# A hybrid attention and SSM decoder layer: z-projection issued one step earlier, PSUM banks handed out anew

### What is the reference?

```python
q, k, v, u = split_projection(rmsnorm(y, mix_norm), w_in)
# A: banded attention in blocks of 128, with sinks and a relative bias
logits = jnp.where(valid, q @ k.T * HEAD_DIM ** -0.5 + rel_bias, NEG_INF)
p = sink_probs(logits, sinks)
attn = p @ v
# B: complex diagonal SSM over u, 32 groups of 16 channels, 64 states each
lam_bar = jnp.exp(lam * dt)
bu = einsum('blgc,gpc->blgp', u, b_bar);  bu[:, 0] += lam_bar * x0
xs = associative_scan(combine, (lam_bar, bu), axis=1)
y = gelu(real(einsum('gcp,blgp->blgc', c_mat, xs)) + d_skip * u)
ssm = y * sigmoid(y @ w_glu + b_glu)
y_p = y_p + concat([attn, ssm]) @ w_out
```

### What was edited?

The function `ssm_pair` is split into pads, z, main and sample parts, and the loop calls them in another order: z of step i+1 is issued behind the main part of step i and ahead of attention block i+1; BzPad of the next group is filled before that group's first z, and so ahead of the y-projection. z still uses banks 4 and 5. All scores use bank 0, attention's output and denominator banks 1 and 2, the sample part bank 3, and y banks 6 and 7 in turn. The sample z now waits in every step for the last reader of the sample bank.

```diff
@@ attn_block
-                    bk = pcnt[0] % 2
+                    bk = 0
...
-            ob, db = 2, 3
+            ob, db = 1, 2
@@ the loop
+        if do_ssm:
+            self.ssm_pads_bz(0)
+            self.ssm_pads_cp(0)
+            self.ssm_tables(0)
+            self.ssm_z(0)
         for i_ in range(16):
             attn_block(i_)
             if do_ssm:
-                self.ssm_pair(i_)
+                kt_, pl_ = i_ // 4, i_ % 4
+                self.ssm_main(i_)
+                if pl_ == 3:
+                    self.ssm_sample(kt_)
+                    if kt_ < 3:
+                        self.ssm_pads_bz(kt_ + 1)
+                if i_ < 15:
+                    self.ssm_z(i_ + 1)
+                if pl_ == 3:
+                    self.ssm_y(kt_)
+                    if kt_ < 3:
+                        self.ssm_pads_cp(kt_ + 1)
@@ ssm_z (the z part of ssm_pair)
+    def ssm_z(self, pr):
...
                     waits=([S['t_bz'], self.ps_rd[ZB[r]]] + [self.tok_u[(kt, ti)] for ti in range(5)]) if s_ == 0 else [],
                     signal=(s_ == 3))
-        zs = self.ps[7]
+        zs = self.ps[3]
...
-                    waits=[self.ps_rd[7]] if (s_ == 0 and r == 0 and pl == 0) else [], signal=(s_ == 3))
+                    waits=[self.ps_rd[3], S['zs_rd']] if (s_ == 0 and r == 0) else [], signal=(s_ == 3))
@@ ssm_y
-        ys = self.ps[7]
+        ys = self.ps[3]
...
-            yb = (6, 4, 5, 6)[3 - l]
+            yb = (6, 7, 6, 7)[3 - l]
```

More of the change, by code:

```diff
@@ L1049, in ssm_begin @@
         self.S = dict(t_j=t_j, tz=tz, ph_rd=None, dve=None, pool=tz[-1], dm_done=[[None], [None]], tab={}, dmc=None, dmp=None,
-                      pad_bz_rd=None, pad_cp_rd=None, xb_rd=None, zs_rd=None, gel=None, pend=[], xf_rd=None)
+                      pad_bz_rd=None, pad_cp_rd=None, tz_tok={}, xb_rd=None, zs_rd=None, gel=None, pend=[], xf_rd=None)
         self.ssm_tok = {}
@@ L1069, in ssm_tables, with ssm_pads_bz @@
         S['tab'][pr] = (t_s, t_c)
-    def ssm_pair(self, pr):
-        P = self.P
-        S = self.S
+    def ssm_pads_bz(self, kt):
+        P, S = self.P, self.S
+        w0 = [self.hT_free, self.t_ssm_setup, self.t_cm_done]
+        tb_ = None
+        for pl_ in range(4):
+            for gg in range(2):
+                tb_ = P.op('act', lambda e, pl_=pl_, gg=gg, kt=kt: e.activation(
+                    out=self.BzPad[:, pl_, :, :, gg, :], in_=self.BzC[:, kt, :, :, :], func=AF.Copy,
+                    scale=self.m3[:, pl_, gg:gg + 1]), waits=w0 + [S['pad_bz_rd']] + self.t_tables)
+        S['t_bz'] = tb_
@@ new lines, in ssm_pads_cp @@
+    def ssm_pads_cp(self, kt):
+        P, S = self.P, self.S
+        w0 = [self.hT_free, self.t_ssm_setup, self.t_cm_done]
+        tc_ = []
+        for hh in range(2):
+            for gg in range(2):
+                for r in range(2):
+                    for pq in range(2):
+                        tc_.append(P.op('pool', lambda e, hh=hh, gg=gg, r=r, pq=pq, kt=kt: e.tensor_copy(
+                            out=self.CpPad[hh][64 * gg:64 * gg + 64, pq, :, r, 2 * (2 * hh + pq) + gg, :],
+                            in_=self.CpC[64 * gg:64 * gg + 64, 4 * kt + 2 * hh + pq, 1:5, r, :]),
+                            waits=w0 + S['tz'] + [S['pad_cp_rd'], S['pool']]))
+        S['t_cp'] = tc_
+        S['pool'] = tc_[-1]
@@ L1074, in ssm_pair @@
+    def ssm_z(self, pr):
+        P, S = self.P, self.S
         kt, pl = pr // 4, pr % 4
         uT = self.uT
-        w0 = [self.hT_free, self.t_ssm_setup, self.t_cm_done]
         ZB = (4, 5)
[L1078 to L1102, removed]
@@ L1119, in ssm_pair, with ssm_main @@
                     uT[:, kt, SEQ + s_:NT:4], start=(s_ == 0), stop=(s_ == 3)),
-                    waits=[self.ps_rd[7]] if (s_ == 0 and r == 0 and pl == 0) else [], signal=(s_ == 3))
+                    waits=[self.ps_rd[3], S['zs_rd']] if (s_ == 0 and r == 0) else [], signal=(s_ == 3))
         if pl == 3:
             S['pad_bz_rd'] = tzs
+        S['tz_tok'][pr] = (tz_, tzs)
+    def ssm_main(self, pr):
+        P = self.P
+        S = self.S
+        kt, pl = pr // 4, pr % 4
+        w0 = [self.hT_free, self.t_ssm_setup, self.t_cm_done]
+        ZB = (4, 5)
+        mul, add, sub = ALU.mult, ALU.add, ALU.subtract
+        zps = [self.ps[ZB[0]], self.ps[ZB[1]]]
+        tz_, tzs = S['tz_tok'][pr]
+        if pl == 0:
+            S['t_x0c'] = P.op('act', lambda e, kt=kt: e.activation(
+                out=self.Xb[:, :, :, 514:530], in_=self.x0[:, 4 * kt:4 * kt + 4, :, :], func=AF.Copy),
+                waits=w0 + [S['xb_rd'], self.t_x0])
+        ta = self.ta
         tb = pr % 2
@@ L1167, in ssm_pair @@
         S['pend'].append((q3, q7, S['t_x0c']))
[L1168 to L1189, removed]
@@ new lines, in ssm_sample, with V @@
+    def ssm_sample(self, kt):
+        P, S = self.P, self.S
+        mul, add, sub = ALU.mult, ALU.add, ALU.subtract
+        ta = self.ta
+        zs = self.ps[3]
+        tzs = S['tz_tok'][4 * kt + 3][1]
+        zv = zs[:, 0:128].rearrange("p (l r b) -> p l r b", l=4, r=2)
+        x0r, x0i = self.x0[:, 4 * kt:4 * kt + 4, 0, :], self.x0[:, 4 * kt:4 * kt + 4, 1, :]
+        bcl = lambda ap: ap[:, 4 * kt:4 * kt + 4].unsqueeze(2).to_broadcast([128, 4, 16])
+        L4r, L4i = bcl(self.pm['L4r'][:]), bcl(self.pm['L4i'][:])
+        q = [ta[:, 64 * i:64 * i + 64].rearrange("p (l b) -> p l b", l=4) for i in range(4)]
+        d = [S['dve']]
+        def V(fn, extra=()):
+            d[0] = P.op('dve', fn, waits=[d[0]] + list(extra))
+            return d[0]
+        V(lambda e: e.tensor_tensor(out=q[0], in0=x0r, in1=L4r, op=mul), [S['t_x0c']])
+        V(lambda e: e.tensor_tensor(out=q[1], in0=x0i, in1=L4i, op=mul))
+        V(lambda e: e.tensor_tensor(out=q[2], in0=x0i, in1=L4r, op=mul))
+        V(lambda e: e.tensor_tensor(out=q[3], in0=x0r, in1=L4i, op=mul))
+        V(lambda e: e.tensor_tensor(out=q[0], in0=q[0], in1=q[1], op=sub))
+        V(lambda e: e.tensor_tensor(out=q[2], in0=q[2], in1=q[3], op=add))
+        V(lambda e: e.tensor_tensor(out=x0r, in0=zv[:, :, 0, :], in1=q[0], op=add), [tzs])
+        t_zs = V(lambda e: e.tensor_tensor(out=x0i, in0=zv[:, :, 1, :], in1=q[2], op=add))
+        S['zs_rd'] = t_zs
+        S['dve'] = t_zs
@@ L1218, in ssm_y @@
                         self.Xb[:, pl, r, 514:530], start=(i == 0), stop=False),
-                        waits=[self.ps_rd[7], S['zs_rd']] if i == 0 else [], signal=False)
+                        waits=[self.ps_rd[3], S['zs_rd']] if i == 0 else [], signal=False)
                     i += 1
@@ L1230, in ssm_y @@
         self._gelu(v3(ys[:, 128:192]), uT[:, kt, SEQ:NT].rearrange("p (b t) -> p t b", t=4), v3(self.ta[:, 0:64]), [t_ys])
-        self.ps_rd[7] = S['gel']
+        self.ps_rd[3] = S['gel']
         self.ssm_y_tok[kt] = S['gel']
```

### What does the profiler show before the change?

How to read it: one execution, slowest core, us unless ns; L and a number is a source line. 1 busy time by engine, 2 the same in 40 slices (tenths; PEclk the granted TensorE clock), 3 DMA queues, 4 the chain that set the end, 5 groups by cost and what they waited for, 6 DMA issues and landing times.

```text
span 1761.9 us, 20860 instructions; the slowest of 8 cores (1750.9 to 1761.9 us)
## 1 busy us (share of the span) xinstructions
PE 1421.2 (81%) x7382; PEld 620.8 (35%) x7382; DVE 648.1 (37%) x1179; ACT 465.8 (26%) x806; POOL 182.3 (10%) x250
## 2 busy tenths in 40 slices
PE   0499998999975887966666655796999999999993
PEld 0044444444432332431121211341444444444440
DVE  0343434432255334247465564335222222222225
ACT  0541120011110025155647472305211100111005
POOL 0000000000000000134334333000000000000000
PEclk9999999999996896977776767896999999999995
DMA  8512212222110121300000001121122122221215
GB/s 233 77 38 37 44 25 41 45 37 36 33 31 9 17 26 13 36 5 1 0 1 0 1 1 29 34 40 24 25 37 39 31 33 49 37 36 29 34 17 197
DMA packets 41780, 65.19 MB, mean 37 GB/s; under 512 B 16904, under 2 KB 21800, under 8 KB 41648
## 3 DMA queue, kind: packets, MB, share of 16 engines
q0 software_dynamic: 23072, 41.20, 14.8%
q1 hardware_dynamic: 18608, 22.67, 4.8%
HBM read 95.90 MB, written 11.17 MB: 61 GB/s over the span
## 4 chain that ended last, share of the span: by engine, by line
PE 72%; ACT 9%; DVE 7%; issue 6%; SPq 3%; DMA 2%; POOL 1%; DVEq 0%; ACTq 0%; POOLq 0%
PE ps L290 18%; PE ps L328 18%; PE ps L295 17%; PE ps L501 4%; PE ps L753 3%; PE ps L236 2%; PE ps L1204 2%; ACT sq L232 2%; SPq L175 2%; PE ps L1107 2%; ACT stage_s L1085 1%; PE ps L1210 1%; DVE hT_s L970 1%; PE ps L614 1%; ACT L599 1%
## 5 line engine op out<-in xcount | busy, mean ns | idle before, releaser
L290 PE MATMUL ps<-hT_s,ws 128*128 128x512 bf16 (+1 forms) x1760 | 355.0, 345 | 3.2 <-ACT sg L301 3.2
L328 PE MATMUL ps<-aT_s,ws 128*128 128x512 bf16 (+1 forms) x1760 | 337.4, 353 | 24.7 <-DVE xT_s L332 24.7
L295 PE MATMUL ps<-hT_s,ws 128*128 128x512 bf16 (+1 forms) x1760 | 351.0, 342 | 0.0
L304 DVE TENSOR_TENSOR aT_s<-ps,sg 128x512 bf16<-128x512 f32 (+1 forms) x220 | 131.1, 598 | 463.4 <-PE ps L295 443.7
L301 ACT ACTIVATE sg<-ps 128x512 f32<-128x512 f32 (+1 forms) x220 | 115.0, 524 | 603.2 <-PE ps L290 598.7
L328 PEld LDWEIGHTS ps<-aT_s,ws 128*128 128x128 bf16 x1760 | 153.6, 100 | 202.9 <-issue 47.2
L290 PEld LDWEIGHTS ps<-hT_s,ws 128*128 128x128 bf16 x1760 | 152.0, 98 | 172.7 <-issue 8.6
L295 PEld LDWEIGHTS ps<-hT_s,ws 128*128 128x128 bf16 x1760 | 151.5, 98 | 167.7 <-issue 2.8
L332 DVE SCALAR_TENSOR_TENSOR xT_s<-ps,xT_s 128x512 f32<-128x512 f32 (+1 forms) x160 | 93.7, 596 | 228.7 <-PE ps L328 228.7
L232 ACT ACTIVATE sq<-xT_s 128x512 bf16<-128x512 f32 (+1 forms) x160 | 80.5, 547 | 308.8 <-PE ps L236 259.3
L236 PE MATMUL ps<-sq,ones_s 128*128 128x512 bf16 (+1 forms) x160 | 71.8, 480 | 74.3 <-ACT sq L232 73.0
(11 more groups left out here) (262 smaller groups left out, 1052.5 us busy)
## 6 DMA issues: line engine op xcount, KB each, us to landing
ws<-wgu POOLq DMA_DIRECT2D x44, 512.0 KB, 5.1
ws<-wd POOLq DMA_DIRECT2D x32, 352.0 KB, 4.4
xT_s<-xT SPq DMA_DIRECT2D x4, 2048.0 KB, 27.5
yT<-xT_s SPq DMA_DIRECT2D x4, 2048.0 KB, 8.1
ws<-win POOLq DMA_DIRECT2D x9, 256.0 KB, 4.2
ws<-wout POOLq DMA_DIRECT2D x8, 256.0 KB, 4.2
stage_s<-scr_f SPq DMA_DIRECT2D x16, 64.0 KB, 4.9
ks<-cK_nat SPq DMA_DIRECT2D x1, 992.0 KB, 10.6
```

The lines of the kernel that those rows point to most:

```text
L290: t_g = P.op('pe', lambda e, kc=kc, t0=t0, n=n, gps=gps, wv4=wv4: e.matmul(gps[:, :n], wv4[:, 0, kc, :], hT[:, kc, t0:t0 + n], start=(kc = ...
L295: t_u = P.op('pe', lambda e, kc=kc, t0=t0, n=n, ups=ups, wv4=wv4: e.matmul(ups[:, :n], wv4[:, 1, kc, :], hT[:, kc, t0:t0 + n], start=(kc = ...
L304: t_a = P.op('dve', lambda e, jj=jj, t0=t0, n=n, ups=ups, sg=sg: e.tensor_tensor(out=aT[:, jj, t0:t0 + n], in0=ups[:, :n], in1=sg[:, :n], ...
L328: t_y = P.op('pe', lambda e, jj=jj, t0=t0, n=n, yps=yps, wv3=wv3: e.matmul(yps[:, :n], wv3[:, jj, :], aT[:, jj, t0:t0 + n], start=(jj == 0 ...
```

### How long did it take before?

| what | before |
|---|---|
| time, median of 3 runs | 1763.13 us |
| profiled execution: time; span of its slowest core | 1763.47 us; 1761.9 us |
| TensorE, VectorE, ScalarE, GpSimd busy | 81%, 37%, 26%, 10% of the span |
| TensorE busy, 780 to 800 us; 980 to 1000 us | 13.61; 8.99 of 20 us |
| chain of the stretch 700 to 1130 us: L501, issue, L1204, L1107 | 11.4%, 13.2%, 8.2%, 7.0% |
| L593 and L596 (score matmuls), mean | 463 and 478 ns |
| L599 (exponential of a score), mean | 597 ns |
| starts of L1131 in three steps of one group | 860.70, 872.24, 887.52 us |
| L1131 to L1161 of one step (VectorE) | 860.70 to 871.72 us |
| TensorE's wait for L1085 (BzPad) in the group at 843 us | 7.0 us |

### What was expected?

The mixer stage's 16-step loop, each step one ring, sets the pace: 12 x 19.0 + 3 x 40.8 + 11 = 361 us against 299.9, so +61; the start adds about 2. Forecast 1825 us, 1802 to 1845.

### Did it help?

The kernel now needs 4.0% more time.

The changed kernel took 1830.66 to 1833.47 us where the kernel before took 1760.90 to 1764.89 us: a ratio of 1.0397, with a 95% interval of 1.0385 to 1.0409, so about 70 us slower.

The account below looks back on a forecast made before the run.

Parts of the forecast that it names:

- 61 for the loop: Mixer loop, first chain to last y: 361 us after the change where it took 299.9 before, so +61.
- 2 for the loop's start: Start of the mixer loop: the other order of pads and tables adds about 2 us.
- A step as one ring of 19.0 us: Steps inside a group of four: normalise 0.6, four reads 2.5, hand-over 0.2, z 3.8, attention about 11.9 us, in sequence.
- the score that waits for its exponential: Attention with one score bank: three later scores take about 1.8 us each, 5.4 in all where 2.4 stood.
- A step over a group's end of 40.8 us: Group's end: chain 11.6, sample update and small z 2.5, y until table load 15.7, exponential 1.9, scores 5.4, tail 3.7.
- Pads and z hidden at a group's end, 9 us: Group's end: pads and z, 9 us, which stood after attention before the change, are hidden.
- The other side: Mixer loop: attention still overlaps the VectorE chain, steps keep about 13 us, time near 1750 us; chance of faster 0.04.

### Why was the prediction right?

**The main cause.** The changed kernel is 70 us slower for two reasons of nearly equal size that lie on one chain. First, z of the next step was put ahead of the next attention block in TensorE's queue but kept its two PSUM banks, so it waits until VectorE has read them, and those reads wait for the attention block before, whose normalisation stands ahead of them in VectorE's queue: 12 waits, 66.0 us in all, of which the trace of the kernel before has none. Putting z back behind attention, and nothing else, brought 1832 down to 1781 us; giving z a second pair of banks, with the order kept, brought it to 1787 us. Second, all scores share one bank, so each score waits for the exponential of the one before: four exponentials take 6.05 us in place of 2.9. Two score banks, with the order kept, brought 1785 us. Measured from the kernel with both undone (1744 us), the order alone costs 41 us, the bank alone 37 us, and both together 88 us. With z's wait the longer attention adds 3.3 us to a step (16.2 to 19.5), without it 2.3 (13.2 to 15.5), as part of it then runs beside VectorE's work. Against this the rest of the change gains about 18 us: with order and bank both undone the kernel took 0.990 times (0.987 to 0.993) what the kernel before took. The gain fits the padded weights' place ahead of the y-projection, as a step over a group's end (from one step's first read of z to the next's, with the y-projection between) became 7.0 us shorter, three times in all.

**The direction and the time** were forecast rightly: slower, 1825 us within 1802 to 1845, and measured 1832. (Its own terms, 1763 us, 61 for the loop and 2 for the loop's start, add up to 1826.)

**A step as one ring of 19.0 us**: the forecast let normalisation, four reads, z and attention of every step follow one another with no overlap. Measured were 19.5 us in the mean of twelve steps and 18.9 in the quickest, so the mechanism held. z took 3.8 us, and from z's end to the next normalisation it was 11.9 us in the quickest step, as forecast, and 12.8 in the next. The mis-sized term is the score that waits for its exponential. The forecast gave each of the three scores that wait for an exponential 1.8 us; the trace has 1.53 us at the higher level (886.75 to 888.28 us, granted clock 0.95) and 1.96 us at the lower (888.28 to 890.24, 0.50), and most ran at 1.96. The three together took 5.75 us in the mean, forecast 5.4, and the first score behind z also ran slower in seven of the twelve steps, by 0.4 us. TensorE was granted 0.60 of full speed in the stretch, 0.71 before. Twelve steps made 5.6 us of the 7 us that the forecast was short.

**A step over a group's end of 40.8 us** measured 40.7, and that agreement is in part luck, as two terms were off to opposite sides: the sample update and the small z matmuls cost 3.2 us ahead of the y-projection, not 2.5, and from the start of y to the next attention's table load it was 15.7 us, as forecast, in one group and 14.0 in the two others, whose first eight y matmuls took 1.89 us in place of 3.57.

**Pads and z hidden at a group's end, 9 us**: the forecast took the filling of the padded weights and z off the chain there. With two score banks in the new order a step over a group's end took 38.6 us where it took 43.8 before; with the 3.2 us that the sample update adds, 8.4 us were hidden. The padded weights alone make most of it: with order and bank undone that step took 36.8 us, 7.0 us less than before, and 7.0 us is what TensorE had waited there for the padded weights.

**The other side** was said to be near 1750 us if attention still overlapped the VectorE chain and steps kept 13 us. The overlap alone does not keep the step at 13 us. With the overlap restored by a second pair of banks for z the step was 15.5 us and the time 1787, because ScalarE's chain with the scores between its exponentials is that long. With z behind attention and two score banks the step was 13.2 us and the time 1744. No run has z early with a second pair of banks and two score banks together, so what that would take stays open.

**The gap that came back in every step.** The Trainium skill, "Perfetto Trace Analysis", section "Optimization Strategy", says that the same gap repeating over a stretch of the kernel, on the engine that should be saturated, can mean that there is not enough SBUF or PSUM for the next tile. The trace here agrees: a gap of 5.4 to 5.8 us ahead of z came back on TensorE in each of the 12 steps inside groups, and it went when z had four banks in place of two. TensorE was not saturated in this stretch, though: it was busy for 188.9 of 355.7 us.

### What carries over to other kernels?

A stage issued one step earlier needs a second place for its output; with one place it waited here for the reader of the step before, and everything queued behind it on that engine waited too. A second place removes the wait but need not gain anything: with one score bank, z early with four banks took the same 15.5 us a step as z behind attention with two, and 1787 us against 1781. When banks are handed out anew, ask of each pair of writer and reader which one alternates: here the scores needed two, and taking one away cost 37 us by itself. Of a change with several parts, undo each alone and both together: the part that was worth having, about 18 us that fit the early padded weights, could not be seen in the whole.

### What did the runs show of the hardware?

Two kinds of matmul of the same size, 128x512 in bf16, behaved differently towards the clock. Rows of two y-projections of the changed kernel, from windows over it (stretch and its length, busy time of TensorE and count, weight loads, VectorE, ScalarE, GpSimd, granted clock, DMA share, GB/s):

```profile
852.10:854.00 1.90, 1.88 (x9) 0.90 (x10) 0.00 (x0) 0.00 (x0) 0.00 (x0) 1.00 0.00 0
854.05:855.60 1.55, 1.55 (x4) 0.35 (x3) 0.00 (x0) 0.00 (x0) 0.00 (x0) 1.00 0.04 11
950.90:954.40 3.50, 3.50 (x9) 1.25 (x10) 0.00 (x0) 0.00 (x0) 0.00 (x0) 0.50 0.00 0
954.50:956.20 1.70, 1.70 (x9) 0.50 (x8) 0.00 (x0) 0.00 (x0) 0.00 (x0) 0.50 0.00 0
```

Eight matmuls over the state `Xb` (L1240) took 1.9 us at granted clock 1.00 (2.4 GHz) and 3.6 us at 0.50 (1.2 GHz), though in both cases TensorE had done the same before: a wait of 11.2 us, z for 3.8 us, a wait of 1.5 us. The four matmuls over `uT` (L1246) that follow them in the queue took 1.8 us at either level, 0.45 us each: from 853.85 to 855.64 us at clock 1.00 and from 954.26 to 956.07 us at 0.50. z, which reads `uT` too, took 3.8 us for eight in every trace, at granted clock 0.50 (856.75 us in the kernel before) and at 1.00 (895.77 us there). What z and these four share is that they read every fourth bf16 element of `uT`; that this is the cause was not tested. The Trainium skill, "SBUF — State Buffer", section "Specifications (TRN2)", says that full bandwidth wants at least two hits in a 16-byte line, and that each cross to a new line pays a penalty. Every fourth bf16 element gives two hits, so by the first of these rules the reads of `uT` would have full bandwidth; the 0.45 us at clock 1.00, about twice the 0.24 us of a matmul over `Xb`, do not bear that out here, if the reads are the cause.
